# Hybrid state-space and pooling block: low lambda powers shared by all pairs, the top level split over two engines, y summed on TensorE, and a new order of the engines' programs

**Profile.** One profiled execution on the slowest core, in us unless ns is written; L12 is line 12 of the kernel. 1 busy time (PEld: TensorE's weight loads), 2 busy tenths in 40 slices (PEclk: granted clock), 3 DMA queues, 4 the chain that ended last, 5 costly groups with the idle time before them and its releaser, 6 DMA issues.

```text
span 639.1 us, 8289 instructions; the slowest of 8 cores (629.7 to 639.1 us)
## 1 busy us (share of the span) xinstructions
PE 481.6 (75%) x3178; PEld 292.2 (46%) x3178; DVE 192.1 (30%) x453; ACT 91.9 (14%) x154; POOL 3.9 (1%) x8
## 2 busy tenths in 40 slices
PE   7799897999989729999966665666666766666664
PEld 3666676788854513565433242433324232333311
DVE  3876867589888861200000000000000000000001
ACT  3832354211130111200000000000000000000011
POOL 0000000000000000000000000000000000000000
PEclk9799798897988858999999999999999999999998
DMA  8989955055587999999999999999999999999991
GB/s 256 331 266 285 332 176 194 0 198 198 198 298 278 320 347 345 332 336 348 339 340 339 340 341 345 342 339 333 342 343 340 347 336 345 332 346 347 337 358 70
DMA packets 26646, 190.80 MB, mean 299 GB/s; under 512 B 2976, under 2 KB 2976, under 8 KB 3744
## 3 DMA queue, kind: packets, MB, share of 16 engines
q1 hardware_dynamic: 26608, 190.28, 87.1%
HBM read 189.74 MB, written 0.52 MB: 298 GB/s over the span
## 4 chain that ended last, share of the span: by engine, by line
PE 32%; DMA 30%; SPq 27%; DVE 5%; issue 3%; ACT 2%; DVEq 0%; ACTq 0%
DMA raw<-weights 28%; SPq L452 26%; PE ps L1269 11%; PE ps L1424 4%; PE ps L1425 4%; PE ps L1426 4%; PE ps L1344 3%; DMA xs<-xT 2%; PE ps L1292 2%; PE ps L1359 2%; PE ps L1315 1%; PE ps L1323 1%; ACT U L541 1%; DVE lam L770 1%; DVE lam L745 1%
## 5 line engine op out<-in xcount | busy, mean ns | idle before, releaser
L1269 PE MATMUL ps<-raw,H 128*64 128x256 f32 x1408 | 166.7, 382 | 72.6 <-DMA raw<-weights 72.6
L1269 PEld LDWEIGHTS ps<-raw,H 128*64 128x64 f32 x1408 | 108.2, 137 | 134.0 <-issue 104.0
L1269 PE MATMUL ps<-raw,F 128*64 128x512 f32 x352 | 84.7, 600 | 41.0 <-DMA raw<-weights 41.0
L1169 DVE SCALAR_TENSOR_TENSOR fr<-ps,fin,sl 128x256 f32<-128x256 f32 x11 | 5.3, 484 | 338.3 <-PE ps L1269 338.3
L1269 PEld LDWEIGHTS ps<-raw,F 128*64 128x64 f32 x352 | 25.1, 136 | 89.5 <-issue 89.2
L1424 PE MATMUL ps<-w_hi,H_hi 128*128 128x512 f32 x128 | 54.2, 423 | 0.0
L1425 PE MATMUL ps<-w_lo,H_hi 128*128 128x512 f32 x128 | 51.6, 403 | 0.0
L1426 PE MATMUL ps<-w_hi,H_lo 128*128 128x512 f32 x128 | 51.2, 400 | 0.0
L641 ACT COPY F<-ps 128x256 f32<-128x256 f32 x11 | 4.1, 372 | 176.8 <-PE ps L1277 176.8
L1424 PEld LDWEIGHTS ps<-w_hi,H_hi 128*128 128x128 f32 x128 | 25.3, 197 | 8.2 <-issue 2.7
L634 ACT ACTIVATE sl<-ps,fin 128x256 f32<-128x256 f32 x11 | 5.2, 473 | 163.4 <-PE ps L1269 163.4
(11 more groups left out here) (164 smaller groups left out, 367.3 us busy)
## 6 DMA issues: line engine op xcount, KB each, us to landing
raw<-weights SPq DMA_DIRECT2D x169, 1024.0 KB, 32.4
xs<-xT SPq DMA_DIRECT2D x4, 1024.0 KB, 14.6
raw<-x_rows SPq DMA_DIRECT2D x4, 1024.0 KB, 10.9
bb<-blocks SPq DMA_DIRECT2D x1, 1536.0 KB, 10.9
near<-x_near SPq DMA_DIRECT2D x1, 640.0 KB, 6.3
c_in<-c_in SPq DMA_DIRECT2D x1, 512.0 KB, 13.0
res_row<-x_own SPq DMA_DIRECT2D x1, 512.0 KB, 11.5
gfin<-norm_final SPq DMA_DIRECT2D x2, 256.0 KB, 12.7
```

Of the source, the lines that this page charges most:

```text
L1269: ins = mm(ps[OWN * h:OWN * h + OWN, bank, at_:at_ + n], stationary, moving[:, n * h:n * h + n], start=first, stop=last)
```

**Timings so far.**

| | before |
|---|---|
| median time | 641.5 us |
| profiled execution: its time, span of the slowest core | 640.7 us, 639.1 us |
| spans of the 8 cores | 629.7 to 639.1 us |
| TensorE matmul busy | 481.6 us (75%) |
| VectorE busy | 192.1 us (30%) |
| ScalarE busy | 91.9 us (14%) |
| read from HBM | 189.74 MB, 298 GB/s over the span |

**Computes.**

```python
h = rms_norm(x, norm_mix)
proj = h @ w_in                                   # [u | v], 1024 columns each
# u: 64 groups of 16 channels, each drives 64 complex states
lam_bar = exp(lam * step)
b_bar = ((lam_bar - 1.0) / lam)[..., None] * bmat
states = scan(s[t] = lam_bar * s[t-1] + b_bar @ ug[t])      # over positions
y = real(einsum('blgp,ghp->blgh', states, cmat)) + d_skip * ug
g = gelu(y)
y_ssm = g * sigmoid(g @ w_glu + b_glu)
# v: trailing means over 2/4/8/16 positions minus the token, per-group linear map
y_pool = (pooled @ w_pool + b_pool) * pool_scale
x = x + concat([y_ssm, y_pool]) @ w_out
h = rms_norm(x, norm_ffn)
x = x + (silu(h @ w_gate) * (h @ w_up)) @ w_down
return rms_norm(x, norm_final)
```

**Change tried.** The lambda powers 0 to 7 are computed once for all 32 pairs, instead of with three levels in each round; each round copies them and doubles three times up to 64 powers. The seventh level is split: ScalarE multiplies by the real part, eight instructions a round, and VectorE adds the other product, sixteen instructions on one pair each. VectorE no longer adds the two halves of the rotated states: TensorE takes four products for each pair instead of two, and one more with a piece of the identity matrix adds the skip term, which ScalarE has multiplied. The sum is read by GELU straight from PSUM. The tiles come in another order, with other slots, the first x and u tiles come in pieces, small jobs have other places, and the programs of ScalarE and VectorE are reordered. In VectorE's and ScalarE's lists below the unchanged ends are left out. (The list of slots, RAW_SLOT, is new too, and the squares of the input rows are taken in the order 3, 1, 0, 2 instead of 3, 2, 1, 0.)

```diff
-    t = [("u", 0, 0), ("rows", 3, 0), ("u", 0, 1), ("v", 0, 0), ("v", 0, 1), ("v", 0, 2), ("v", 0, 3), ("v", 1, 0),
-         ("rows", 2, 0), ("v", 1, 1), ("v", 1, 2), ("u", 0, 2), ("v", 1, 3), ("rows", 1, 0), ("pool", 0, 0),
-         ("u", 0, 3), ("rows", 0, 0), ("u", 1, 0), ("u", 1, 1), ("u", 1, 2), ("u", 1, 3), ("out", 8, 0),
-         ("glu", 0, 0), ("out", 9, 0), ("out", 10, 0), ("glu", 1, 0), ("out", 0, 0), ("out", 11, 0), ("out", 12, 0),
-         ("out", 1, 0), ("out", 13, 0), ("out", 14, 0), ("out", 15, 0), ("out", 2, 0), ("glu", 0, 1), ("out", 3, 0),
-         ("glu", 1, 1), ("out", 4, 0), ("out", 5, 0), ("out", 6, 0), ("out", 7, 0)]
+    t = [("u", 0, 0), ("u", 0, 1), ("v", 0, 0), ("v", 0, 1), ("rows", 3, 0), ("v", 0, 2), ("v", 0, 3), ("v", 1, 0),
+         ("v", 1, 1), ("v", 1, 2), ("v", 1, 3), ("u", 0, 2), ("pool", 0, 0), ("rows", 1, 0), ("rows", 0, 0),
+         ("rows", 2, 0), ("u", 0, 3), ("u", 1, 0), ("u", 1, 1), ("glu", 0, 0), ("u", 1, 2), ("glu", 1, 0),
+         ("out", 8, 0), ("u", 1, 3), ("out", 0, 0), ("out", 9, 0), ("out", 1, 0), ("out", 2, 0), ("out", 10, 0),
+         ("out", 11, 0), ("glu", 0, 1), ("out", 3, 0), ("out", 4, 0), ("out", 5, 0), ("out", 12, 0), ("out", 6, 0),
+         ("out", 13, 0), ("out", 14, 0), ("out", 15, 0), ("out", 7, 0), ("glu", 1, 1)]
...
-            ("out", 8, 0), ("out", 9, 0), ("out", 10, 0), ("out", 11, 0), ("out", 12, 0), ("out", 13, 0),
-            ("out", 14, 0), ("out", 15, 0), ("glu", 0, 0), ("glu", 1, 0), ("glu", 0, 1), ("glu", 1, 1),
+            ("out", 8, 0), ("out", 9, 0), ("glu", 0, 0), ("out", 10, 0), ("out", 11, 0), ("out", 12, 0),
+            ("out", 13, 0), ("out", 14, 0), ("out", 15, 0), ("glu", 1, 0), ("glu", 0, 1), ("glu", 1, 1),
...
+    RT = at("RT", [P, 2, RK, OWN], f32, R_HA)
+    lam_base = at("lam_base", [P, 2, PAIRS, 8], f32, keep_at["res_row"])
+    base_tmp = at("base_tmp", [P, 2, PAIRS, 4], f32, R_HA + 2 * KB)
...
         place(AT["u", 0, 0], -1, ("xp", 0))
+        place(AT["u", 0, 0], -1, ("xp", 1))
+        place(AT["u", 0, 0], -1, ("xp", 2))
+        place(AT["u", 0, 0], -1, ("xp", 3))
         place(AT["u", 0, 0], 3, ("v", 0))
-        place(AT["u", 0, 0], 7, ("v", 1))
-        place(AT["u", 0, 0], 11, ("v", 2))
-        place(AT["u", 0, 0], 11, ("v", 3))
-        place(AT["u", 0, 0], 15, ("v", 4))
-        place(AT["u", 0, 1], 3, ("v", 5))
-        place(AT["u", 0, 1], 7, ("v", 6))
-        place(AT["u", 0, 1], 7, ("v", 7))
-        place(AT["u", 0, 2], 7, ("PLt", 0))
+        place(AT["u", 0, 0], 3, ("v", 1))
+        place(AT["u", 0, 0], 7, ("v", 2))
+        place(AT["u", 0, 0], 7, ("v", 3))
+        place(AT["u", 0, 0], 11, ("v", 4))
+        place(AT["u", 0, 0], 11, ("v", 5))
+        place(AT["u", 0, 0], 15, ("v", 6))
+        place(AT["u", 0, 1], 3, ("v", 7))
+        place(AT["u", 0, 1], 7, ("PLt", 0))
+        place(AT["u", 0, 1], 11, ("pool", 0))
         place(AT["u", 0, 2], 7, ("lamTr", 0))
-        place(AT["u", 0, 2], 11, ("pool", 0))
         place(AT["u", 0, 2], 11, ("lamTi", 0))
         place(AT["u", 0, 3], 15, ("jpool", 0))
-        place(AT["u", 0, 3], 15, ("lamTr", 1))
-        place(AT["u", 0, 3], 15, ("Z", 0))
-        place(AT["u", 0, 3], 15, ("lamTi", 1))
-        place(AT["u", 1, 0], 3, ("ut", 0))
-        place_bu(0, (AT["u", 1, 0], 7), (AT["u", 1, 0], 8), (AT["u", 1, 0], 9), (AT["u", 1, 0], 10))
+        place(AT["u", 1, 0], 3, ("lamTr", 1))
+        place(AT["u", 1, 0], 7, ("Z", 0))
+        place(AT["u", 1, 0], 11, ("lamTi", 1))
+        place(AT["u", 1, 0], 15, ("ut", 0))
+        place_bu(0, (AT["u", 1, 1], 3), (AT["u", 1, 1], 4), (AT["u", 1, 1], 5), (AT["u", 1, 1], 6))
         place_bu(1, *((AT["u", 1, 1], 15),) * 4)
-        place(AT["u", 1, 1], 15, ("Z", 1))
-        place(AT["u", 1, 3], 3, ("C", 0))
-        place(AT["u", 1, 3], 15, ("lamTr", 2))
-        place(AT["u", 1, 3], 15, ("C", 1))
-        place(AT["u", 1, 3], 15, ("lamTi", 2))
-        place(AT["out", 8, 0], 3, ("ut", 1))
-        place(AT["out", 8, 0], 3, ("Z", 2))
+        place(AT["u", 1, 2], 11, ("Z", 1))
+        place(AT["u", 1, 3], 3, ("lamTr", 2))
+        place(AT["u", 1, 3], 7, ("lamTi", 2))
+        place(AT["u", 1, 3], 15, ("C", 0))
+        place(AT["u", 1, 3], 15, ("ut", 1))
+        place(AT["out", 8, 0], 3, ("C", 1))
         place_bu(2, *((AT["out", 9, 0], 3),) * 4)
+        place(AT["glu", 0, 0], 3, ("Z", 2))
         place(AT["out", 13, 0], 3, ("lamTr", 3))
-        place(AT["out", 15, 0], 3, ("lamTi", 3))
-        place_bu(3, *((AT["glu", 0, 0], 3),) * 4)
-        place(AT["glu", 1, 0], 3, ("Z", 3))
-        place(AT["glu", 1, 0], 3, ("C", 2))
+        place(AT["out", 14, 0], 3, ("lamTi", 3))
+        place_bu(3, *((AT["out", 15, 0], 3),) * 4)
+        place(AT["out", 15, 0], 3, ("C", 2))
+        place(AT["out", 15, 0], 3, ("Z", 3))
         place(AT["glu", 1, 0], 3, ("C", 3))
         place(AT["glu", 0, 1], 3, ("jglu", 0))
-        place(AT["out", 0, 0], 3, ("jglu", 1))
+        place(AT["glu", 1, 1], 3, ("jglu", 1))
...
             sp.dma_start(cs[:, :], small).then_inc(cs_full, 16)
+            sp.dma_start(xs[:, 0:2, :], xT[0, :, 0:2]).then_inc(x_first, 16)
             sp.dma_start(near[:, :], x_near).then_inc(xn_full, 16)
-            load(0)
-            load_x(0)
+            sp.dma_start(raw[RAW_SLOT[AT["u", 0, 0]]][:, 0:2 * NW], weights[0, :, 0:2 * NW]).then_inc(u_first, 16)
+            sp.dma_start(raw[RAW_SLOT[0]][:, 2 * NW:], weights[0, :, 2 * NW:]).then_inc(raw_full[RAW_SLOT[0]], 16)
+            load(1)
+            sp.dma_start(xs[:, 2:4, :], xT[0, :, 2:4]).then_inc(x_full[0], 16)
             load_x(1)
-            for n in range(1, 5):
-                load(n)
+            load(2)
             load_x(2)
-            for n in range(5, 13):
+            for n in range(3, 10):
                 load(n)
             sp.dma_start(c_in[:, :, :, :], c_raw_in).then_inc(c_full, 16)
-            load(13)
+            for n in range(10, 14):
+                load(n)
             load_x(3)
-            for n in range(14, 20):
+            for n in range(14, 17):
                 load(n)
             sp.wait_ge(near_sq, 1)
             sp.dma_start(bb[:, :], blocks).then_inc(bb_full, 16)
-            for n in range(20, 41):
+            for n in range(17, 41):
                 load(n)
             wait_tile(sp, AT["out", 15, 0])
+            sp.wait_ge(lam_low, ROUNDS)
             sp.dma_start(res_row[:, :, :], x_own).then_inc(xo_full, 16)
             for n in range(41, TILES):
...
+            def lam_scaled(r):
+
+                act.wait_ge(lam_low, r + 1)
+                for k in range(RK):
+                    nc.scalar.activation(lam[:, :, k, 0:P // 2], lam[:, :, k, P // 2:P], ACT.Copy,
+                                         scale=lp[:, 6, 0, RK * r + k:RK * r + k + 1]).then_inc(lam_scl, 1)
...
                 elif kind == "gelu":
-                    wait_emptied(act, ("C", r))
-                    nc.scalar.activation(g_f[:, 2 * r:2 * r + 2, :], y_sb[:, :, :], ACT.Gelu).then_inc(g_rdy, 1)
+                    wait_aux(act, ("C", r))
+                    nc.scalar.activation(g_f[:, 2 * r:2 * r + 2, :],
+                                         ps[:, 4, 0:2 * OWN].rearrange("p (n t) -> p n t", n=2), ACT.Gelu).then_inc(freeB, 1)
+                elif kind == "du":
+                    wait_emptied(act, ("ut", r))
+                    for n in range(4 * r, 4 * r + 4):
+                        last = nc.scalar.activation(du[:, n, :], u_ownT[:, n, :], ACT.Copy,
+                                                    scale=cs[:, C_DSKIP + n:C_DSKIP + n + 1])
+                    last.then_inc(du_rdy, 1)
...
             table_set(ACT.Sqrt)
+            x_hi(0, 1)
             small_act("near sq", 0)
             small_act("near root", 0)
             hi(0)
-            x_hi(0)
+            small_act("trig", 0)
             small_act("pms", 0)
-            x_hi(1)
             hi(1)
-            small_act("trig", 0)
-            for r in range(8):
-                small_act("xp", r)
+            hi(2)
+            x_hi(1, 4)
+            small_act("xp", 0)
+            small_act("xp", 1)
+            small_act("xp", 2)
+            small_act("xp", 3)
+            small_act("xp", 4)
+            small_act("xp", 5)
+            small_act("xp", 6)
+            small_act("xp", 7)
+            x_hi(4, 8)
             small_act("rows", 3)
-            hi(2)
-            x_hi(2)
             hi(3)
-            small_act("rows", 2)
+            x_hi(8, 12)
+            small_act("v", 0)
+            small_act("pl", 0)
             hi(4)
             hi(5)
-            small_act("v", 0)
+            lam_scaled(0)
+            x_hi(12, 16)
...
-        def lam_start(eng, step):
-            step(eng.memset(lam[:, 0, :, P - 1:P], 1.0))
-            step(eng.memset(lam[:, 1, :, P - 1:P], 0.0))
+        def lam_low_powers(eng, step, settle):
+
+            step(eng.memset(lam_base[:, 0, :, 7:8], 1.0))
```

(255 more changed lines are left out.)

4 lines of the change are left out of this document (2 added, 2 removed).

**Effect.** New time over old: 1.0072, so slower.

The change made the kernel slower: a ratio of 1.0072 to the kernel before (95% interval 1.0041 to 1.0103, 21 runs of each), which is 641.5 x 1.0072 = 646.1 us.

What follows compares the result with a forecast made beforehand. The weight stream was taken as the limit, its end moving with the u stage's: 3.1 (v wait) + 3 (idle) + 2 (clock) - 1 (products) = 7 us, so 641.5 - 7 = 634.5 us, between 624 and 645 us.

Steps and rivals of the forecast that it cites:

- from 180 us on the stream is saturated: After the u stage: DMA engines at 0.96, so VectorE savings there shorten only TensorE's idle time, 18 us.
- A gain of 7 us at its end: End of the u stage, near 180 us: 3.1 + 3 + 2 - 1 us earlier, moving the kernel's end one for one.
- the wait for the last v tile: u stage: v tiles come earlier than the row tiles, which can take away a 3.1 us wait.
- The risk of a later start: Trigonometry before the pooling matrix delays TensorE, which also waits for a v tile: 6 us beyond savings, 648 us; slower overall 0.18.
- The extra products: u stage, TensorE: more numerous products of C cost about as much as the round of C that leaves, a microsecond.
- 15 to 20 us less of its time: VectorE in all: loses most small levels and the adding of rotated states; lines 745 and 770 are 13.7 and 13.6 us.
- the weight stream sets the end: From 318 us on the weight stream is the limit: DMA engines 0.97 busy at 331 GB/s.
- the end of the kernel moves with the end of the u stage: Slots come free when u tiles are done, fixing the bytes left; the end moves one for one, near 180 us.

**Why the prediction was wrong.**

**The main cause.** The change puts C of the third round of pairs (round 2; C turns states into y) and the GELU that empties its bank ahead of Z of the last round (the state in front of the core's positions) on TensorE, and both ahead of the first tile of glu's second half. So Z had to wait for C and for its GELU. On core 2 it began at 214.6 us instead of 211.3 us, and the glu tile at 216.5 us instead of 207.9 us. The queue of weight transfers needs two buffers that become free with Z, and it stood still for 13.5 us. The DMA engines idled 4.8 of the 40 us from 200 to 240 us, where they had not idled before. With that one order put back in the changed kernel Z began at 205.7 us, the queue waited 7.8 us for it, the DMA share rose from 0.88 to 0.97, and the mean span of the cores under 646 us fell from 637.6 to 633.2 us (before the change: 635.7 us). In the kernel before, the same order alone cost less, 1.5 us of mean core span, with a ratio of 1.0013 that is not clear of 1, so its price depends on what surrounds it. The Trainium skill, PSUM — Partial Sum Buffer, section "Engine vs sequencer instructions", says that matmuls start and complete in program order. The trace agrees: Z's matmuls use nothing of C's result, but stand behind it in the program and write the bank that it fills, and from C's first matmul to Z's first there were 7.2 us.

**The step that failed** was that from 180 us on the stream is saturated, so that only the end of the u stage counts and what happens after it changes TensorE's idle time alone. A share of 0.96 was a property of the old order. Buffers are handed back one by one by TensorE's program in that very stretch, and an order that makes TensorE wait with full buffers behind it stops the queue. The prediction followed the new order through the u stage only, and not through the glu and output tiles.

**The u stage did not pay as forecast.** A gain of 7 us at its end was forecast. Its last matmul began at 165.95 us on core 2 instead of 166.83 us; over cores 2 to 5 the mean was 167.4 us, against 168.8 us over the eight cores before. On core 2 the second half of u began 9.6 us earlier (96.64 instead of 106.24 us), but much of that was work moved: Z of the first round and two transposes went from the first half into the second, and two more transposes came into it from behind the stage. The clock was at 0.90 there against 0.94. The prediction counted no work as moved. Its 3.1 us for the wait for the last v tile was core 3's; on core 2 that wait was 1.0 us.

**The start.** The risk of a later start by the new order of trigonometry and pooling matrix had been named; the real cost was another. Four warm-up matmuls fewer left TensorE idle for 4.5 us and at half the clock, 1.2 GHz, for the pooling matmuls. With 12 of them again, besides the order of C put back, u began at 25.7 us instead of 30.7 us and the mean core span was 630.5 us against 633.2 us with the order alone; the kernel was then 0.43% faster than before (0.9957, 0.9925 to 0.9989). The Trainium skill, TensorE: Matmul & The Clock Gate, section "What's actually happening", says that "the default state is throttled, and activity releases the throttle"; the half clock after the idle time agrees.

**C was mis-sized.** The extra products were put at a microsecond. A round took 3.3 us instead of 0.7 us at full clock, and on core 2 6.1 and 4.9 us in the two later rounds, where the clock was lower (0.79 from 200 to 240 us) and, in the first of them, a gap of 1.2 us lies inside. With the five matmuls a pair alone in the kernel before, it took 1.0029 of its time (1.0001 to 1.0057). They are not the main cause: with two products again in the changed kernel the ratio was 1.0067, since Z then waited as long for VectorE's sum of y.

**VectorE.** 15 to 20 us less of its time were estimated. From 4 to 262 us on core 2 it was busy for 170.2 us instead of 184.0 us, 13.8 us less, since the sixteen small instructions a round of the top level cost 12.9 us in all.

**What was right** is that the weight stream sets the end, and that the end of the kernel moves with the end of the u stage as long as nothing behind it stops the queue. With the five matmuls a pair alone the u stage ended 2.7 us later and the mean core span rose by 2.2 us. With the two faults mended u's last matmul began at 163.1 us (mean of the six cores under 646 us) instead of 168.8 us, and the mean core span was 630.5 us instead of 635.4 us. Some two thirds of that lead are there when u begins, at 25.9 us instead of 29.7 us in the same means. So the rest of the change is worth about 5 us of mean core span, near the 7 us forecast, but through a start that the forecast had counted as a risk; how much the lighter VectorE gives and how much the new order of tiles was not tried apart.

**What stays open** is the exact size of the slowdown. In 110 of the changed kernel's 138 cores the mean granted clock was below 0.93, against 18 of 226 before, and such cores are 1 to 4 us longer; at 0.93 or more the mean spans are 636.5 and 635.3 us, 1.2 us apart instead of 1.9 us, while with VectorE's second H put back, where every core was at 0.93 or more, the mean was 637.5 us. At the same clock the order of C is still worth about 4 us (632.4 us with it put back).

**What to carry to other kernels.**

When a stream with a fixed number of buffers sets the end, ask of each reordering which buffer's last reader now stands behind a wait, also in stretches where the stream looks saturated. In an engine's fixed program a job that waits for a long chain belongs behind the work that is ready. And when warm-up work at the start is cut, look at the granted clock of what follows it.

**What the runs showed that was not expected.**

C's 32 matmul records of a round took 0.69 us before, 0.022 us each; with five matmuls a pair the 80 records took 3.3 us, 0.041 us each, at full clock. Why each takes twice as long was not tried.
